# A recurrence on 64x64 products: the second head in the opposite half of the partitions, and a running sum kept on TensorE

## The chip, the cores and the metric

One NeuronCore of one Trainium2 chip runs the whole program. The metric is the device time of one execution in microseconds (us). Engines are named as the profile names them: PE (TensorE), PEld (its weight loads), DVE (VectorE), ACT (ScalarE), POOL (GpSimd), SP (SyncE).

## The reference, cut to what matters

The program is one inference step of a two-layer decoder. The change is inside the first layer's RWKV-7 recurrence, for 512 prompt rows and 16 heads of 64 channels:

```python
def wkv7_scan(r, w, k, v, a, b, s0):
    def step(s, inp):
        r_t, w_t, k_t, v_t, a_t, b_t = inp
        sa = jnp.einsum('bhij,bhj->bhi', s, a_t)
        s = s * w_t[:, :, None, :] + sa[..., None] * b_t[:, :, None, :] + v_t[..., None] * k_t[:, :, None, :]
        return s, jnp.einsum('bhij,bhj->bhi', s, r_t)
```

## The kernel before, in words

All arithmetic is f32. The 512 rows are cut into 8 chunks of 64 rows, the 16 heads into 8 pairs. Within a chunk the recurrence is written as products of 64x64 matrices, among them the inverse of a triangular matrix. A pair has 16 such units: q (0 to 3) counts pairs of chunks, h is the head, r says which chunk of its pair. A unit lies in the 64 partitions `hs(r)`, that is 0 to 63 or 64 to 127.

The pairs are pipelined over iterations `it` from -1 to 9, each of 8 stages `s`. Iteration `it` prepares pair a = it+1, inverts the matrices of pair b = it, applies them for pair c = it-1 and finishes pair d = it-2. The instruction order of each engine is written out by hand in `pe_rwkv`, `act_rwkv` and `dve_rwkv`; every engine works its list in order, and semaphores tie them together. Iteration -1 (`pe_first_pair`) prepares the first pair between the products of the projections (L649). In iterations 1 to 6 all four pairs are at work; iteration 0 has no pair c, iterations 7 and 8 prepare nothing, and iteration 8 inverts nothing.

What the steps of the prediction touch:

- `pe_inverse`, stages 0 to 3: with U (upper) and Lp (lower) it squares both (L1223, L1224), forms Ak times V (L1226, stage 0 alone) and Lp times T (L1228, stages 1 to 3). That is 48, 48, 32 and 16 products. ACT copies U, Lp and AV out of PSUM (L1243 to L1246), DVE adds the product to T (L1256) and makes the first T, U plus the identity, at L1453. Stages 4 to 7 work at 16 and 32 rows (L1217, L1230, L1232).
- `pe_post`: T times AV (L1277, 16 products of 128 columns), copied to WU by ACT (L1339); then L1285, L1287 and L1289 (48 products), L1295, and in stage 3 L1303 with L1304 (32 products).
- `pe_prep_in` (L1135, L1136) runs twice in stage 0; its second half waits until ACT has read the first half's banks (L1375, L1376).
- `pe_second` and `pe_first` transpose the token rows of pair a: V and AR in stage 3 (L1159, 16 transposes), BK in stage 4 (L1093, 16). ACT copies them out (L1396, L1397, then L1400, L1401), and the products L1165 wait for the last copy (`tok_ev`), since they write the same two banks.
- In stage 1 DVE takes At and DB from PSUM (L1351, L1354) and goes on with pair a (L1423 to L1431); L1085 of stage 2 waits for L1431. In stage 6 L1105 waits for ACT's L1469.
- `pe_chunk` (L1324) with DVE's L1331 is the chain over the 8 chunks, two steps a stage. L666 works on the conditioning vectors, 16 records of weights that SP loads.

A product of 64 rows of weights with 64 columns of weights uses one quadrant of the array: its rows are the partitions that it reads, its columns the partitions that it writes. Where reading and writing are both `hs(r)`, only two of the four quadrants are used. This is so at L1223 to L1228, L1277, L1303 and L1304:

```python
mm = pe.matmul(bank[1][p, i], Lp[p, h, q], Tt[p, h, q], start=True, stop=True)
```

At L1285 to L1289, L1165, L1099 and L1232 the reading and the writing half are chosen apart, and all four quadrants are used. In the trace every f32 product is two records and every transpose is one; a record's shape is given as rows*columns of the weights.

Of the kernel before, what the change touches and what calls it, by code (L numbers as in the profile page):

```python
# [75 lines left out]
def allocate(nc, ctx, io):  # L76
# [106 lines left out]
    B.WU = sb(st, "WU", [128, NQ, 2, 2, HD])  # L183
# [3 lines left out]
    B.Y0 = sb(st, "Y0", [128, NQ, 2, HD])  # L187
# [7 lines left out]
    B.UVm = B.WU[:, 0:2].rearrange("p q h k j -> p (q h k) j")  # L195
# [656 lines left out]
TILES4 = [(h, r) for h in range(2) for r in range(2)]  # L852

# [59 lines left out]
def pe_rwkv(pe, B):  # L913
# [158 lines left out]
def pe_first(pe, B, a, c, d, s):  # L1072
# [14 lines left out]
    if prep and s == 4:  # L1087
        pe.wait_ge(S("tok_ev"), 2 * a + 1)
        pe.wait_ge(S("prep_dve"), 6 * a + 6)
        for i in range(2):  # L1090
            for q in range(NQ):
                for h in range(2):
                    mm = pe.transpose(bank[5 + h][:, at(NQ * i + q)], B.BK[hs(h), i, at(q, 128)], ident[hs(h), hs(h)])  # L1093
                    if (i, q) == (1, NQ - 1):
                        mm.then_inc(S("tok_mm"), 1)
    if prep and s == 5:
        pe.wait_ge(S("gram_ev"), 3 * a + 1)
        for q, h, r in UNITS4:
            mm = pe.matmul(bank[5 + h][hs(r), at(q, 128)], B.BK[hs(h), 0, chunk(q, r)], B.AR[a % 2][hs(h), :, chunk(q, r)], start=True, stop=True)  # L1099
# [49 lines left out]
def pe_second(pe, B, a, b, c, d, s):  # L1149
# [3 lines left out]
    if prep and s == 3:  # L1153
        pe.wait_ge(S("prep_dve"), 6 * a + 4)
        pe.wait_ge(S("prep_dve"), 6 * a + 5)
        for i, src in enumerate([B.rkv[2][:, a], B.AR[a % 2][:, 0]]):
            for q in range(NQ):
                for h in range(2):
                    mm = pe.transpose(bank[5 + h][:, at(NQ * i + q)], src[hs(h), at(q, 128)], ident[hs(h), hs(h)])  # L1159
                    if (i, q) == (1, NQ - 1):  # L1160
                        mm.then_inc(S("tok_mm"), 1)
    if prep and s == 4:
        pe.wait_ge(S("tok_ev"), 2 * a + 2)
        for q, h, r in UNITS4:
            mm = pe.matmul(bank[5 + h][hs(r), at(q, 128)], B.BK[hs(h), 1, chunk(q, r)], B.AR[a % 2][hs(h), :, chunk(q, r)], start=True, stop=True)  # L1165
            if q == NQ - 1:
                mm.then_inc(S("gram_mm"), 1)
# [31 lines left out]

def pe_inverse(pe, B, b, s):  # L1200
    S, bank = B.sem, B.bank
    U, L, Lp, Tt, X, Ti = B.U, B.L, B.Lp, B.Tt[b % 2], B.X, B.Ti
    if s == 0:
        pe.wait_ge(S("gram_ev"), 3 * (b + 1))
        pe.wait_ge(S("tok_ev"), 2 * (b + 1))
        if b >= 1:
            pe.wait_ge(S("inv_dve"), 7 * b)
    else:
        if s in (1, 2, 3):
            pe.wait_ge(S("inv_act"), 5 * b + s)  # L1210
        if s in (5, 7):
            pe.wait_ge(S("inv_act"), 5 * b + (s + 3) // 2)
        if s >= 2:
            pe.wait_ge(S("inv_dve"), 7 * b + s - 1)
# [3 lines left out]
    for q, h, r in UNITS4:  # L1218
        p, i = hs(r), at(h * NQ + q)
        turned, n = hs(q % 2), 2 * h + q // 2  # L1220
        if s <= 2:
            if s < 2:
                pe.matmul(bank[0][p, i], Lp[p, h, q], U[p, h, q], start=True, stop=True)  # L1223
            mm = pe.matmul(bank[2][p, i], U[p, h, q], Lp[p, h, q], start=True, stop=True)  # L1224
        if s == 0:
            mm = pe.matmul(bank[1][p, i], B.Ak[p, h, q], B.tokV[b % 2][p, q, hs(h)], start=True, stop=True)  # L1226
        if s in (1, 2, 3):
            mm = pe.matmul(bank[1][p, i], Lp[p, h, q], Tt[p, h, q], start=True, stop=True)  # L1228
        if s in (4, 6):
            mm = pe.matmul(bank[1 + r][turned, at(n)], L[p, h, q], Tt[p, h, q], start=True, stop=True)  # L1230
        if s in (5, 7):
# [5 lines left out]
def act_inverse(act, B, b, s):  # L1237
    S, bank = B.sem, B.bank
    flat = lambda t: t.rearrange("p h q t -> p (h q t)")
    if s in (0, 1, 2, 4, 6):  # L1240
        act.wait_ge(S("inv_mm"), 16 * b + 2 * s + 2)
        if s < 2:
            act.activation(flat(B.U[:]), bank[0], ACT.Copy)  # L1243
        if s == 0:
            act.activation(B.AV[b % 2][:, :, :, 1, :], bank[1].rearrange("p (h q i) -> p q h i", h=2, q=NQ), ACT.Copy)
        act.activation(flat(B.Lp[:]) if s <= 2 else B.Ti.rearrange("p n r t -> p (n r t)"), bank[2 if s <= 2 else 0], ACT.Copy).then_inc(S("inv_act"), 1)  # L1246


def dve_inverse(dve, B, b, s):
    S, bank = B.sem, B.bank  # L1250
    quad = lambda i: bank[i].rearrange("p (h q t) -> p h q t", h=2, q=NQ)
    Tt = B.Tt[b % 2]
    if s:
        dve.wait_ge(S("inv_mm"), 16 * b + 2 * s + 2)
    if s in (1, 2, 3):
        dve.tensor_tensor(Tt[:], quad(1), Tt[:], ALU.add).then_inc(S("inv_dve"), 1)  # L1256
    if s in (4, 6):
        m = B.offu[16 if s == 4 else 32]
        dve.tensor_tensor(B.X, B.ps[:, 1:3, 0:256].rearrange("p r (n t) -> p r n t", n=NQ),
                          m[:].unsqueeze(1).unsqueeze(1).to_broadcast([128, 2, NQ, CH]), ALU.mult).then_inc(S("inv_dve"), 1)  # L1260
    if s in (5, 7):
        T2 = Tt[:].rearrange("p h (n q) t -> p q (h n) t", q=2)
        dve.tensor_tensor(T2, B.ps[:, 1:3, 0:256].rearrange("p q (n t) -> p q n t", n=NQ), T2, ALU.add).then_inc(S("inv_dve"), 1)


def pe_post(pe, B, c, s):
    S, bank = B.sem, B.bank
    x = c % 2
    if s == 0:
        pe.wait_ge(S("inv_dve"), 7 * (c + 1))  # L1270
        pe.wait_ge(S("inv_act"), 5 * c + 1)
# [3 lines left out]
        for q, h, r in UNITS4:  # L1275
            n = 2 * q + h
            mm = pe.matmul(bank[3 + n // 4][hs(r), at(n % 4, 128)], B.Tt[x][hs(r), h, q], B.AV[x][hs(r), q, h].rearrange("s k j -> s (k j)"),  # L1277
                           start=True, stop=True)
            if n == 7:
                mm.then_inc(S("post_mm"), 1)  # L1280
# [2310 lines left out]
```

## Time and profile before

| | us |
|---|---|
| three runs | 1834.39, 1826.50, 1822.44 |
| median of the three | 1826.5 |
| profiled execution, first to last instruction | 1824.3 |
| iteration 3 in it, from the first product of stage 0 to the next one's | 43.4 |

The profiled execution's own time is listed only as this span; what lies around it is taken as the 2.2 us to the median. The recurrence with iterations -1 to 9 runs from about 205 to 640 us in it. Iteration 3 (385.97 to 429.40 us) stands for iterations 1 to 6. Times in the trace are counted from the span's start.

### The profile page before, as it was taken

How to read it: one execution, taken by the hardware profiler on the slowest of the kernel's cores; microseconds unless marked ns; L12 is line 12 of the kernel's file. 1: busy time of each engine (PE TensorE's matmuls, PEld its weight loads, DVE VectorE, ACT ScalarE, POOL GpSimd, SP SyncE). 2: the span in 40 equal slices, each digit the busy share in tenths (PEclk: the TensorE clock that was granted, in tenths of full speed). 3: DMA queues.
4: the chain of work that ended last, by engine and by line, in shares of the span. 5: the costliest groups of instructions: out<-in, count | busy, mean ns of one | idle time of the engine just before them, and what ended most of it. 6: DMA issues, size and time to landing. Idle time of an engine off the chain costs nothing.

```text
span 1824.3 us, 53901 instructions
## 1 busy us (share of the span) xinstructions
PE 1708.8 (94%) x23793; PEld 1366.5 (75%) x23793; DVE 652.9 (36%) x1688; ACT 521.7 (29%) x1337; POOL 148.4 (8%) x219
## 2 busy tenths in 40 slices
PE   5999999999998898999999999999999989999996
PEld 3877777777776576999987764687776777999984
DVE  4341115777775333111112500313886241111114
ACT  3112213333332113111112400313998131111113
POOL 2111100000000002000000100000332002000002
PEclk8999999999999998999999999998999989999998
DMA  8665846333444588999999795355000389999944
GB/s 321 205 228 202 274 122 193 108 108 109 123 115 146 161 224 330 414 416 417 418 396 231 206 240 144 120 141 138 2 2 2 102 339 354 415 415 418 418 175 176
DMA packets 195433, 413.66 MB, mean 227 GB/s; under 512 B 53702, under 2 KB 135330, under 8 KB 186722
## 3 DMA queue, kind: packets, MB, share of 16 engines
q1 hardware_dynamic: 176434, 358.08, 57.0%
q0 software_dynamic: 11040, 39.85, 6.0%
q10 hardware_dynamic: 7760, 12.79, 1.9%
q8 instruction: 160, 2.62, 0.6%
q14 instruction: 39, 0.32, 0.1%
HBM read 356.97 MB, written 57.91 MB: 227 GB/s over the span
## 4 chain that ended last, share of the span: by engine, by line
PE 43%; issue 8%; ACT 5%; DVE 3%; DMA 1%; POOL 1%; DVEq 0%; another core or an unknown queue 0%; ACTq 0%; SPq 0%; POOLq 0%
PE bank L2089 12%; PE bank L2084 6%; PE bank L2102 5%; PE bank L2108 4%; PE bank L1792 3%; PE bank L3010 3%; PE bank L3157 1%; ACT region_a L3258 1%; ACT region_a L3268 1%; POOL x_slots L1913 1%; PE bank L3121 1%; PE bank L2938 1%; PE bank L2076 1%; ACT kvtok L3258 1%; PE bank L2120 1%
## 5 line engine op out<-in xcount | busy, mean ns | idle before, releaser
L2084 PE MATMUL bank<-wg,slot_x 128*32 128x384 f32 x1056 | 119.3, 492 | 1.7 <-issue 0.9
L2089 PE MATMUL bank<-wg,slot_x 128*32 128x128 f32 x1056 | 120.8, 275 | 0.0
L2089 PE MATMUL bank<-wu,slot_x 128*32 128x128 f32 x1056 | 119.6, 273 | 0.4 <-issue 0.4
L2089 PEld LDWEIGHTS bank<-wg,slot_x 128*32 128x32 f32 x1056 | 116.2, 111 | 3.0 <-issue 0.5
L2084 PE MATMUL bank<-wu,slot_x 128*32 128x384 f32 x1056 | 118.2, 488 | 0.0
L2089 PEld LDWEIGHTS bank<-wu,slot_x 128*32 128x32 f32 x1056 | 113.5, 110 | 0.9 <-issue 0.9
L649 PE MATMUL bank<-xm,wp 128*128 128x272 f32 x480 | 113.8, 395 | 0.1
L2108 PE MATMUL bank<-wd,actT 128*32 128x256 f32 (+1 forms) x640 | 107.3, 326 | 0.0
L2102 PE MATMUL bank<-wd,actT 128*32 128x384 f32 x960 | 106.7, 486 | 0.0
L649 PEld LDWEIGHTS bank<-xm,wp 128*128 128x128 f32 x480 | 90.1, 190 | 21.2 <-issue 2.7
L2550 DVE COPY actT<-bank 128x192 f32<-128x192 f32 x30 | 10.7, 358 | 225.3 <-PE bank L2120 225.3
L2321 ACT ACTIVATE ys<-bank 128x384 f32<-128x384 f32 x32 | 15.7, 490 | 261.0 <-PE bank L2108 261.0
L2887 PE MATMUL bank<-region_a,fT 128*128 128x512 f32 x192 | 82.7, 593 | 0.0
L2108 PEld LDWEIGHTS bank<-wd,actT 128*32 128x32 f32 x640 | 70.1, 110 | 16.7
L2544 DVE TENSOR_TENSOR act<-bank,act 128x384 f32<-128x384 f32 x32 | 17.8, 558 | 156.8 <-PE bank L2089 156.8
L2887 PEld LDWEIGHTS bank<-region_a,fT 128*128 128x128 f32 x192 | 36.4, 190 | 45.7 <-issue 45.7
L1224 PE MATMUL bank<-Lp,U 64*64 64x64 f32 x768 | 63.4, 220 | 0.0
L1224 PEld LDWEIGHTS bank<-Lp,U 64*64 64x64 f32 x768 | 61.0, 136 | 0.4 <-issue 0.4
L3289 POOL TENSOR_SCALAR region_a<-region_a 128x128 f32<-128x128 f32 (+3 forms) x48 | 35.0, 728 | 320.0 <-DVE region_a L3434 320.0
L657 ACT ACTIVATE rkv<-bank 128x272 f32<-128x272 f32 x48 | 18.9, 397 | 147.0 <-PE bank L649 138.3
L649 PE MATMUL bank<-rkv,wp 128*128 128x272 f32 x256 | 60.2, 394 | 0.0
L3010 PE MATMUL bank<-fT,region_a 128*128 128x272 f32 x256 | 58.9, 393 | 0.0
(678 smaller groups left out, 3990.1 us busy)
## 6 DMA issues: line engine op xcount, KB each, us to landing
wg<-in_moe_w_gate_dram SPq DMA_DIRECT2D x22, 2048.0 KB, 17.2
wu<-in_moe_w_up_dram SPq DMA_DIRECT2D x22, 2048.0 KB, 17.4
wd<-in_moe_w_down_dram SPq DMA_DIRECT2D x22, 2048.0 KB, 17.9
xT<-in_ada_w_dram SPq DMA_DIRECT2D x40, 1024.0 KB, 5.3
w<-in_moe_w_gate_dram SPq DMA_DIRECT2D x10, 2048.0 KB, 16.9
fT<-in_moe_w_up_dram SPq DMA_DIRECT2D x10, 2048.0 KB, 16.5
gall<-in_moe_w_down_dram SPq DMA_DIRECT2D x10, 2048.0 KB, 17.6
wp<-in_rwkv_w_rkv_dram SPq DMA_DIRECT2D x24, 512.0 KB, 4.3
```

What stands on the lines that cost most here:

```text
L649: mm = pe.matmul(B.bank[rkv_bank(n)][:, 0:HALF], B.wp[g % WP][:, k, :], B.xm[g // KT][:, k, half(h)], start=k == 0, stop=k == KT - 1)
L657: act.activation(B.rkv[g // KT][:, g % KT, half(h)], B.bank[rkv_bank(n)][:, 0:HALF], ACT.Copy).then_inc(S("rkv_ev"), 1)
L1224: mm = pe.matmul(bank[2][p, i], U[p, h, q], Lp[p, h, q], start=True, stop=True)
L1792: mm = pe.matmul(B.bank[out_bank(q)][:, 0:HALF], w[k], x[:, k, half(h)], start=k == 0, stop=k == KT - 1)
L2084: mm = pe.matmul(ps[32 * j:32 * j + 32, 0:GW], x[:, k, 32 * j:32 * j + 32], w[:, k, 0:GW], start=k == 0, stop=k == KT - 1)
L2089: mm = pe.matmul(ps[96:128, q * 128:(q + 1) * 128], x[:, kk, 32 * q:32 * q + 32], w[:, kk, GW:FF], start=kk == 0, stop=kk == KT - 1)
L2102: mm = pe.matmul(bank[4 + b][32 * j:32 * j + 32, 0:384], act_piece(a, k, j), w[:, k, b * 384:(b + 1) * 384], start=k == 0, stop=k == 3)
L2108: mm = pe.matmul(bank[4 + b2][96:128, at:at + n], act_piece(a, k, q), w[:, k, col:col + n], start=k == 0, stop=k == 3)
L2887: mm = pe.matmul(bank[4 + n % 4], B.fT[:, k, cols(t)], B.wkv[:, k, c * 512:(c + 1) * 512], start=k == 0, stop=k == KT - 1)
L3010: mm = pe.matmul(bank[n % 8][:, 0:HALF], B.wq[j % 2][:, k, :], B.fT[:, k, half(h)], start=k == 0, stop=k == KT - 1)
L3258: act.activation(dst, src, ACT.Copy).then_inc(S("pt_ev"), 1)
L3289: return eng.tensor_scalar(v, v, B.sm[u % NSC][:, h:h + 1], B.gates[:, i, g:g + 1], ALU.mult, ALU.mult)
```

## The change

- Head 1's units lie in the opposite half: where head 0 has chunk r in half r, head 1 reads half p and writes half `p ^ h`, so the two heads' products use all four quadrants. The tiles whose rows must lie swapped (tokV, tokk, tokb, Ak, Rk, Rb, WU, Y0 of head 1) are made so.
- To make them, the transposes of V and BK for head 1 become two of 64 columns each, one written as a transpose, one as a product with the identity (`pe_turned_swapped`); head 0 keeps a transpose of 128 columns (`pe_turned`). AR's transposes stay.
- T is no longer added on DVE: PSUM sums an identity product with T (`pe_total_kept`) and Lp times T (`pe_total_added`), and ACT copies T out. Stage 0 does the same with U and the identity. This adds 80 products a pair (32, 16, 16, 16 in stages 0 to 3), so that stages 0 to 3 have 64, 64, 48 and 48, with Ak times V now in stage 3.
- Products that would write the same bank and half from both row halves are kept apart by a wait of PE for its own earlier products.
- Stage 3 of pairs b and c is interleaved in `pe_third`.
- DVE loses L1256 (three times a pair) and L1453; ACT gains four copies a pair.

```diff
+def pe_turned(pe, B, row, h, q, n, last):
+
+    mm = pe.transpose(B.bank[5 + h][:, at(n)], row[hs(h), at(q, 128)], B.ident[hs(h), hs(h)])
...
+def pe_turned_swapped(pe, B, row, q, n, last):
+
+    m0 = pe.transpose(B.bank[6][hs(0), at(n)], row[hs(1), chunk(q, 1)], B.ident[hs(1), hs(1)])
+    m1 = pe.matmul(B.bank[6][hs(1), at(n)], row[hs(1), chunk(q, 0)], B.ident[hs(1), hs(1)], start=True, stop=True)
...
-                for h in range(2):
-                    mm = pe.transpose(bank[5 + h][:, at(NQ * i + q)], B.BK[hs(h), i, at(q, 128)], ident[hs(h), hs(h)])
...
+                pe_turned(pe, B, B.BK[:, i], 0, q, NQ * i + q, (i, q) == (1, NQ - 1))
+                pe_turned_swapped(pe, B, B.BK[:, i], q, NQ * i + q, (i, q) == (1, NQ - 1))
...
+        for q in range(NQ):
+            pe_turned(pe, B, B.rkv[2][:, a], 0, q, q, False)
+            pe_turned_swapped(pe, B, B.rkv[2][:, a], q, q, False)
+        for q in range(NQ):
+            for h in range(2):
+                pe_turned(pe, B, B.AR[a % 2][:, 0], h, q, NQ + q, q == NQ - 1)
...
+def pe_total_kept(pe, B, b, s, h, q, p):
+    kept = B.Tt[b % 2] if s else B.U
+    return pe.matmul(B.bank[1 + h][hs(p ^ h), at(q)], B.id64[hs(p)], kept[hs(p), h, q], start=True, stop=False)
...
+def pe_third(pe, B, b, c):
...
+    if post:
+        pe.wait_ge(S("post_dve"), 3 * c + 2)
+        pe_chunk(pe, B, c, 1)
+    if inverse:
+        pe.wait_ge(S("inv_act"), 6 * b + 3)
+    pe_rows_beside(pe, B, b, c, 0)
+    if inverse:
+        for q in (2, 3):
+            for h, p in TILES4:
+                pe_total_kept(pe, B, b, 3, h, q, p)
+            for h, p in TILES4:
+                mm = pe_total_added(pe, B, b, 3, h, q, p)
+                if (q, h) == (3, 1):
+                    mm.then_inc(S("inv_mm"), 1)
+    if post:
+        pe.wait_ge(S("post_mm"), 20 * c + 14)
+    pe_rows_beside(pe, B, b, c, 1)
...
+def pe_rows_beside(pe, B, b, c, h):
...
+            if post:
+                pe.matmul(B.bank[4][hs(p ^ h), at(NQ * h + q)], B.Rk[x][hs(p), h, q], B.tokV[x][hs(p), q, hs(h)], start=True, stop=False)
+            if inverse and q < 2:
+                pe_values(pe, B, b, g, 2 * q, p)
+            elif inverse:
+                pe_total_kept(pe, B, b, 3, g, q - 2, p)
...
+    def upper(h, q, p):
+        return pe.matmul(bank[0][hs(p ^ h), at(NQ * h + q)], Lp[hs(p), h, q], U[hs(p), h, q], start=True, stop=True)
+
+    def lower(h, q, p):
+        return pe.matmul(bank[1 + h][hs(p ^ h), at(NQ + q)], U[hs(p), h, q], Lp[hs(p), h, q], start=True, stop=True)
...
+        for q in range(NQ):
+            for h, p in TILES4:
+                pe_total_kept(pe, B, b, s, h, q, p)
+            for h, p in TILES4:
+                mm = pe_total_added(pe, B, b, s, h, q, p)
...
+        if s < 2:
+            pe.wait_ge(S("inv_mm"), inv_count(b, s) - 4)
+            for q, p in CROSSED:
+                m0, m1 = lower(0, q, p), upper(1, q, p)
...
-    if s in (1, 2, 3):
-        dve.tensor_tensor(Tt[:], quad(1), Tt[:], ALU.add).then_inc(S("inv_dve"), 1)
...
+    if s < 4:
+        ins = act.activation(B.Tt[b % 2][:].rearrange("p h q t -> p h (q t)"), ps[:, 1:3, 0:256], ACT.Copy)
...
-        dve.tensor_tensor(n8(B.Tt[a % 2]), n8(B.U), m8(B.id64[:]), ALU.add)
```

PE in stages 3 and 4 of an iteration with all pairs, from the end of the sample products (XAR, UV) over the transposes of V (rkv) and AR to the chunk step (At) and stage 4, before:

```order
L1531 MATMUL bank<-UV,GT 64x64
L1159 MATMUL bank<-ident,rkv 128x64 x8
L1159 MATMUL bank<-ident,AR 128x64 x8
L1324 MATMUL bank<-STh,At 64x64 x2
L1217 MATMUL bank<-ident,Tt 128x128 x4
```

and of the change, the last of the four triples for V and what follows it:

```order
L858 MATMUL bank<-ident,rkv 128x64
L865 MATMUL bank<-ident,rkv 64x64
L866 MATMUL bank<-ident,rkv 64x64
L858 MATMUL bank<-ident,AR 128x64 x8
L1431 MATMUL bank<-STh,At 64x64 x2
L1337 MATMUL bank<-ident,Tt 128x128 x4
```

The eight transposes of V in a row became four triples, each of a 128-row output and two 64-row outputs; AR's eight stay together.

PE in stage 4, from the conditioning product L666 over the transposes of BK, the sample products and a chunk step to the first products of AR with BK, before:

```order
L666 MATMUL bank<-xT,cact 32x256 x8
L1093 MATMUL bank<-ident,BK 128x64 x16
L1530 MATMUL bank<-ident,XAR 64x64
L1531 MATMUL bank<-UV,GT 64x64
L1530 MATMUL bank<-ident,XAR 64x64
L1531 MATMUL bank<-UV,GT 64x64
L1324 MATMUL bank<-STh,At 64x64 x2
L1165 MATMUL bank<-AR,BK 64x128 x16
```

and of the change, the last of the eight triples and what follows it:

```order
L858 MATMUL bank<-ident,BK 128x64
L865 MATMUL bank<-ident,BK 64x64
L866 MATMUL bank<-ident,BK 64x64
L1635 MATMUL bank<-ident,XAR 64x64
L1636 MATMUL bank<-UV,GT 64x64
L1635 MATMUL bank<-ident,XAR 64x64
L1636 MATMUL bank<-UV,GT 64x64
L1431 MATMUL bank<-STh,At 64x64 x2
L1188 MATMUL bank<-AR,BK 64x128 x2
L1193 MATMUL bank<-AR,BK 64x64 x4
```

The 16 transposes of BK became eight such triples, and the products behind them are split by 64 columns for head 1.

ACT from the copies of inverse 0 to those of inverse 1, before (fT is sg and ta of the pair being prepared):

```order
L1243 ACTIVATE U<-bank 128x512
L1245 ACTIVATE AV<-bank 128x8x64
L1246 ACTIVATE Lp<-bank 128x512
L1375 ACTIVATE fT<-bank,half_cols 128x272
L1376 ACTIVATE fT<-bank,half_cols 128x272
L1375 ACTIVATE fT<-bank,half_cols 128x272
L1376 ACTIVATE fT<-bank,half_cols 128x272
L1339 ACTIVATE WU<-bank 128x1024
```

and of the change:

```order
L1355 ACTIVATE U<-bank 128x512
L1357 ACTIVATE Lp<-bank 128x512
L1359 ACTIVATE Tt<-bank 128x512
L1482 ACTIVATE fT<-bank,half_cols 128x272
L1483 ACTIVATE fT<-bank,half_cols 128x272
L1482 ACTIVATE fT<-bank,half_cols 128x272
L1483 ACTIVATE fT<-bank,half_cols 128x272
L1446 ACTIVATE WU<-bank 128x1024
```

Three copies still stand ahead of the tanh of pair a; the AV copy moved to stage 3, and T's took its place.

## Rows read from the trace of the kernel before

**Rows 1.** The page's first part: busy time, share of the span, instructions.
```profile
PE 1708.8 (94%) x23793; PEld 1366.5 (75%) x23793; DVE 652.9 (36%) x1688; ACT 521.7 (29%) x1337; POOL 148.4 (8%) x219
```

**Rows 2.** Stretches of PE: the first pair's preparation, then iteration 3 (length, busy, clock, DMA).
```profile
205.10:261.00 55.90, 55.90 (x425) 1.00 0.61 196
385.97:429.40 43.43, 39.88 (x1052) 1.00 0.38 113
```

**Rows 3.** Waits of PE in iteration 3: in us, times, longest.
```profile
PE bank L1105 <- ACT yt L1469: 1.5, 1, 1.5
PE bank L1085 <- DVE fT L1431: 1.1, 1, 1.1
```

**Rows 4.** Stretches of PE, iteration 3: inverse 0, L1277, inverse 1, inverse 2, L1303 with L1304.
```profile
385.97:388.82 2.85, 2.85 (x95) 1.00 0.21 34
389.63:391.33 1.70, 1.70 (x34) 1.00 0.90 183
393.63:396.40 2.77, 2.77 (x98) 1.00 0.02 6
...
399.12:400.88 1.76, 1.76 (x68) 1.00 0.00 0
...
405.15:407.06 1.91, 1.91 (x72) 1.00 0.00 0
```

**Rows 5.** Stretches of PE, iteration 3: L1285 to L1289, then L1165, then L1232.
```profile
396.58:397.92 1.34, 1.34 (x94) 1.00 0.00 0
...
412.64:413.47 0.83, 0.83 (x31) 1.00 0.87 252
413.56:414.03 0.47, 0.47 (x38) 1.00 0.91 357
```

**Rows 6.** Instructions of ACT in order, iteration 3, after inverse 0 (start, length).
```profile
389.08 0.60 ACT L1243 ACTIVATE U<-bank 128x512 f32<-128x512 f32 x1 [2.25 <-PE bank L1226]
...
390.89 0.51 ACT L1376 ACTIVATE fT<-bank,half_cols 128x272 f32<-128x272 f32 x1
```

**Rows 7.** DVE and PE in order, iteration 3, stages 1 and 2; then DVE's group L1256.
```profile
398.36 0.69 DVE L1351 TENSOR_TENSOR At<-bank,id 128x512 f32<-128x512 f32 x1 [0.84 <-PE bank L1289]
...
401.98 0.72 DVE L1431 TENSOR_TENSOR fT<-bank,fT 128x544 f32<-128x544 f32 x1
...
402.75 0.50 PE L1085 MATMUL bank<-BK,blk_ones 128*128 128x272 f32 x1 [1.08 <-DVE fT L1431]
...
L1256 DVE TENSOR_TENSOR Tt<-bank,Tt 128x512 f32<-128x512 f32 x3 | 2.1, 692 | 0.6 <-PE bank L1228 0.4
```

**Rows 8.** PE in order at three places where the shape of the weights changes.
```profile
15.34 0.27 PE L391 MATMUL bank<-ident,vs 64*128 64x64 f32 x1
...
15.55 0.33 PE L391 MATMUL bank<-ident,vs 128*128 128x128 f32 x1
...
418.35 0.46 PE L1177 MATMUL bank<-ident,yt 64*128 64x64 f32 x8
418.75 0.25 PE L1181 MATMUL bank<-ident,yt 64*64 64x32 f32 x2
...
428.65 0.60 PE L1196 MATMUL bank<-ident,STs 128*64 128x128 f32 x4
429.08 0.38 PE L676 MATMUL bank<-ident,xT 128*128 128x128 f32 x2
```

**Rows 9.** Stretch of PE, iteration 3: the 16 transposes L1093.
```profile
410.72:411.20 0.48, 0.48 (x18) 1.00 0.00 0
```

**Rows 10.** PE in order, iteration 3: the first records of L1165.
```profile
412.64 0.34 PE L1165 MATMUL bank<-AR,BK 64*64 64x128 f32 x4 [0.23 <-ACT tokb L1401]
```

**Rows 11.** Stretches of all engines, iteration 0: a lower clock, then inverse 1.
```profile
269.92:273.33 3.41, 3.41 (x54) 2.54 (x47) 2.22 (x6) 0.61 (x1) 0.00 (x0) 0.50 0.29 49
271.00:275.01 4.01, 4.01 (x99) 4.01 (x96) 1.21 (x5) 0.00 (x0) 0.00 (x0) 0.71 0.67 203
```

**Rows 12.** Waits of PE in iteration 0.
```profile
PE bank L666 <- DMA xT<-in_ada_w_dram: 1.1, 2, 0.7
```

More of the change, by code:

```diff
@@ L852, with inv_count @@
 TILES4 = [(h, r) for h in range(2) for r in range(2)]
+CROSSED = [(q, p) for q in range(NQ) for p in range(2)]
+def pe_turned(pe, B, row, h, q, n, last):
+    mm = pe.transpose(B.bank[5 + h][:, at(n)], row[hs(h), at(q, 128)], B.ident[hs(h), hs(h)])
+    if last:
+        mm.then_inc(B.sem("tok_mm"), 1)
+def pe_turned_swapped(pe, B, row, q, n, last):
+    m0 = pe.transpose(B.bank[6][hs(0), at(n)], row[hs(1), chunk(q, 1)], B.ident[hs(1), hs(1)])
+    m1 = pe.matmul(B.bank[6][hs(1), at(n)], row[hs(1), chunk(q, 0)], B.ident[hs(1), hs(1)], start=True, stop=True)
+    if last:
+        m0.then_inc(B.sem("tok_mm"), 1)
+        m1.then_inc(B.sem("tok_mm"), 1)
+def inv_count(b, s):
+    return 28 * b + (6 * s + 6 if s < 2 else 4 * s + 8 if s < 4 else 2 * s + 14)
 def hs(h):
@@ L1155, in pe_second @@
         pe.wait_ge(S("prep_dve"), 6 * a + 5)
[L1156 to L1161, printed above, removed]
+        for q in range(NQ):
[4 more added lines that the diff above has]
+                pe_turned(pe, B, B.AR[a % 2][:, 0], h, q, NQ + q, q == NQ - 1)
     if prep and s == 4:
         pe.wait_ge(S("tok_ev"), 2 * a + 2)
[L1164 to L1167, printed above, removed]
+        for q in range(NQ):
+            for r in range(2):
+                mm = pe.matmul(bank[5][hs(r), at(q, 128)], B.BK[hs(0), 1, chunk(q, r)], B.AR[a % 2][hs(0), :, chunk(q, r)], start=True, stop=True)
+                if q == NQ - 1:
+                    mm.then_inc(S("gram_mm"), 1)
+            for k in range(2):
+                for r in range(2):
+                    mm = pe.matmul(bank[6][hs(r ^ k), at(2 * q + k)], B.BK[hs(1), 1, chunk(q, r)], B.AR[a % 2][hs(1), k, chunk(q, r)], start=True, stop=True)
+                    if (q, k) == (NQ - 1, 1):
+                        mm.then_inc(S("gram_mm"), 1)
     if 0 <= d < PAIRS and s == 5:
@@ new lines, in pe_rows_beside @@
+def pe_rows_beside(pe, B, b, c, h):
+    S = B.sem
+    inverse, post = 0 <= b < PAIRS, 0 <= c < PAIRS
+    x, g = c % 2, 1 - h
+    for q in range(NQ):
+        for p in range(2):
+            if post:
[4 more added lines that the diff above has]
+                pe_total_kept(pe, B, b, 3, g, q - 2, p)
+        for p in range(2):
+            if post:
+                mm = pe.matmul(B.bank[4][hs(p ^ h), at(NQ * h + q)], B.Rb[x][hs(p), h, q], B.WU[hs(p), h, q, 1], start=False, stop=True)
+                if q == NQ - 1:
+                    mm.then_inc(S("post_mm"), 1)
+            if inverse and q < 2:
+                pe_values(pe, B, b, g, 2 * q + 1, p)
+            elif inverse:
+                mm = pe_total_added(pe, B, b, 3, g, q - 2, p)
+                if q == NQ - 1 and g == 0:
+                    mm.then_inc(S("inv_mm"), 1)
@@ L1274, in pe_post @@
         pe.wait_ge(S("ada_ev"), late_vector(c) + 1)
[L1275 to L1280, printed above, removed]
+        for q, p in CROSSED:
+            for h in range(2):
+                mm = pe.matmul(bank[3 + h][hs(p ^ h), at(q, 128)], B.Tt[x][hs(p), h, q], B.AV[x][hs(p), q, h].rearrange("s k j -> s (k j)"),
+                               start=True, stop=True)
+                if q == NQ - 1:
+                    mm.then_inc(S("post_mm"), 1)
     if s == 1:
```

149 lines of the change are left out of this document (78 added, 71 removed).

## The prediction

> **What bounds the kernel now.** I read the page first. PE is busy for 94% of the span [rows 1], but its ends are modelled, so that says little. Then the view of stretches: iteration 3 takes 43.43 us, in which PE is busy for 39.9; while the first pair is prepared, from 205 to 261 us, PE is busy for 55.9 of 55.9 us [rows 2]. Third, the waits of PE in iteration 3. The two long ones are 1.5 us for ACT before L1105 and 1.1 us for DVE before L1085 [rows 3]; the others are 0.3 or less. So PE's own list, with its order and its record spacing, is the pace of the recurrence, and a few short chains over ACT and DVE add to it. What follows the recurrence (output projection, router, experts) is started by its end, so I carry a shift at its end over to the end of the run one to one.
>
> The spacing of PE's records is the next thing to see. Two records make a product. Inverse 0 has 96 records in 2.85 us, inverse 1 96 in 2.77, inverse 2 64 in 1.76, L1303 with L1304 64 in 1.91: 28 to 30 ns a record on two quadrants. L1277 (128 columns) has 32 in 1.70 us: 53 ns [rows 4]. (The view's counts differ by a few, as it counts what is under way at an edge; mine are from the code.) On four quadrants it is half: L1285 to L1289 show 94 records in 1.34 us, 14.3 ns; L1232 32 in 0.47, 14.7; L1165, at 128 columns, 32 in 0.83, 26 ns [rows 5]. So the doubling that the change is after is in this trace already, on other lines.
>
> The Trainium skill ("TensorE: Matmul & The Clock Gate", Back-to-back issue gap) speaks against that: it puts a floor of about 25 ns under the spacing of matmuls of 1 to 64 columns. By that rule, an estimate, the 448 records of a pair's four inverse stages would take 11.2 us where 288 now take about 8.3, and the sum below would be about 5 us worse in each iteration. The trace disagrees, with its 14.3 ns [rows 5], and I leave the rule out of the sum.
>
> **The change, part by part (one full iteration, 1 to 6).** All as PE's time up to a point in its list, after minus before.
>
> Stage 0: 64 products, 128 records at 14.6 ns, 1.87 us instead of 2.85: -0.98. L1277 goes from 1.70 to 0.83: -0.87. But the second half of the preparation behind it waits for ACT's L1376, and ACT still makes three copies first. From PE's last record of inverse 0 (388.82) to the end of L1376 (390.89 + 0.51) are 2.58 us [rows 4, 6]; that stays. PE would come there 1.8 us earlier than now and finds ACT done only 1.05 earlier. So stage 0 gives -1.05, and L1277's gain is mostly a new wait of 0.7 us.
>
> Stage 1: 128 records, 1.87 instead of 2.77: -0.90, sum -1.95. L1285 to L1289 keep their rate. ACT's third copy here delays its exponentials by half a us; DVE needs them only behind L1085. In stages 0 and 1 PE now waits once for its own first products, with the last 16 products queued behind and ACT waiting for those; the 64 records between (0.93 us) cover it.
>
> Stage 2: 96 records, 1.40 instead of 1.76. But L1085 waits for L1431, which ends 4.34 us after L1351 started (398.36 to 402.70), and L1351 starts when L1289 is through [rows 7]. That chain is DVE's own work without a gap, and no L1256 lies in it. So the 0.36 us goes into the wait, which grows from 1.1 to 1.5; sum still -1.95.
>
> Stage 3: 80 products, 160 records at 14.6 ns, 2.34 us. Before, L1228's 32 records at 29 ns and rows L1303, L1304: 0.93 + 1.91 = 2.84. That is -0.50, sum -2.45. The wait for PE's own products has 32 other records (0.47 us) as cover; the latency of a record is 0.22 us. I price it at zero, and at 0.3 us if the cover fails.
>
> Transposes: here the change costs. Before, 16 transposes of one shape follow each other in 0.48 us [rows 9]. After, each q is a triple: one record of 64*128, one transpose of 64 columns, one product with the identity (two records of 64*64). Where the weights' shape changes, the array drains. A single 64*128 record at 15.34 us is followed by the next shape at 15.55, 0.20 us later. After a run of records whose weights were loaded ahead it is less: the last of L1177's eight starts at 418.59 (its end, 418.81, less 0.22), and L1181 at 418.75, so 0.15 us [rows 8]. A counter-row: 128*64 transposes run into 128*128 ones at their own spacing, four records from 428.65 to 429.08, 0.11 us each [rows 8]. So a transpose's column count may not matter, but each triple still has one change into the product and one out of it. A triple then takes 0.20 (change) + 0.11 (two records in one quadrant, one after the other, as in the counter-row) + 0.15 (change) = 0.46 us. Bounds: 0.52 if every change costs 0.20; 0.12 if none costs anything (two pairs of records at 58 ns in a quadrant). I take 0.46, as the nearest rows are those with 64 rows of weights.
>
> V: four triples and AR's eight, 1.84 + 0.30 instead of 0.48: +1.65, sum -0.8. BK: eight triples, 7 x 0.46 + 0.31 = 3.53 to the last record instead of 0.48: +3.05, sum +2.25. Behind BK nothing absorbs it: its last record starts at 411.20, ACT copies tokk and tokb, and L1165 starts at 412.64, waiting for the second [rows 9, 10]. Those 1.44 us stay. The chunk step between them, which now waits for DVE, is covered then. Splitting head 1's products of 128 columns into two of 64 costs 0.05 more: +2.3 us an iteration.
>
> Nothing behind L1165 changes on PE. ACT's four copies of T and AV more than before lie where it idles or behind other copies (inverse 3's copy of T has 2.8 us of PE work before L1217 needs it). DVE loses three L1256 of 0.69 us and L1453, 2.8 us in all [rows 7], but the waits of PE for DVE [rows 3] are chains without them, so I price that at zero; at most, were DVE the pace, it is 2.8 us an iteration.
>
> **The sum.** Iterations 1 to 6: 6 x 2.3 = +13.8. Iteration -1: only the transposes, on a PE that never waits [rows 2]: +1.65 + 3.05 = +4.7. Iteration 0 has nothing of pair c: -1.0 - 0.9 - 0.4; stage 3 alone has 64 of its 96 records still on two quadrants, +1.4; transposes +4.7; its 1.1 us of waiting for the weights of L666 [rows 12] takes some of this up: +2.7. Iteration 7 has no transposes: -1.0 - 0.9 - 0.9 - 0.4 - 0.5, of which I count 3.3. Iteration 8: L1277, -0.8, and a wait between the two halves of the rows, +0.3. Together +17.4 us. On the profiled execution's 1824.3 us that gives 1841.7, and with the 2.2 us from there to the median of the runs 1844.
>
> **Rivals.**
>
> 1. Shape changes cost nothing in these triples, and the change ends faster. For it: the counter-row [rows 8]. Against: L1177 to L1181 and L391, both with 64 rows of weights. With 0.12 us a triple V costs +0.2 and BK +0.5: -1.7 an iteration, -10 for six, +0.7 for iteration -1, about -0.3 for iteration 0, -3.8 for 7 and 8: -13 us, 1813. It takes over below 0.27 us a triple, where an iteration breaks even. The Trainium skill ("TensorEngine Tiling (Array Packing)", Key Properties) says that a change of tiling mode drains TensorE; the 0.15 and 0.20 us agree, the 128*64 row does not.
>
> 2. The clock falls. In iteration 0 a stretch of 3.41 us shows 0.50 granted, the lower level of 1.2 GHz, after PE had waited for ACT and then run small products; inverse 1 took 4.01 us there instead of 2.77 [rows 4, 11]. The BK triples with the wait for ACT behind them make 5 us in which PE works little, in iterations 0 to 6. Against: the waits of 1.1 to 1.5 us now leave the clock at 1.00 [rows 2]. Price: seven falls of 1.24 us, +9: 1853; from one fall in two iterations on, the slowdown passes 1%.
>
> 3. DVE sets the pace after all, and its 2.8 us come back in each of seven iterations: -20, 1824. Against: it is idle before L1351, waiting 0.84 us for PE [rows 7].
>
> **How the numbers follow.** A measurement of this kernel can tell about 1%, 18 us, from no change. My forecast gets 0.60; its own range, from a triple of 0.41 to 0.52 and small misses at the waits, is 1835 to 1853, so of it 0.33 is within 1% and 0.27 slower. Rival 1 gets 0.15 (0.04 faster, 0.11 same), rival 2 0.20 (0.02 same, 0.18 slower), rival 3 and the rest 0.05 (0.04 faster, 0.01 same). That is 0.08 faster, 0.47 same, 0.45 slower. The range 1816 to 1862 leaves out most of rival 1 and the far end of rival 2.
>
> **What would show it.** Right: the records of the four inverse stages at 14 to 15 ns; L865 about 0.2 us or L866 after it that much behind, and the eight BK triples in 3.5 us; L1085 still waiting 1.5 us for DVE; a wait of 0.7 us before the second half of the preparation; iterations of 45.7 us. Wrong: triples of 0.3 us or less (rival 1), a granted clock under 1.00 in the recurrence (rival 2), or the waits of PE for DVE gone (rival 3).

## The result and the profile after

The changed kernel takes 1898.8 us (median of 4 runs, 1894.9 to 1905.7) beside 1826.5 us before: 1.038 times as long, 95% interval 1.035 to 1.042. The forecast was 1844, its range ended at 1862. The loss is 72 us where I had 17.

First the page of the changed kernel; the last row is the queue that brings instructions (packets, MB, share).

```profile
span 1903.9 us, 57077 instructions
...
PE 1753.0 (92%) x25393; PEld 1384.5 (73%) x25393; DVE 633.3 (33%) x1656; ACT 538.2 (28%) x1369; POOL 148.6 (8%) x219
...
q8 instruction: 173, 2.83, 0.6%
```

PE has 1600 records more than in [rows 1], each with its weight load, and a smaller busy share of a longer span. So it now waits, or runs slower, somewhere. The view of stretches of PE tells where: iterations 3 and 4, then 200 to 700 us, which holds nearly all of the recurrence (length, busy, granted clock, DMA share, GB/s).

```profile
413.45:465.64 52.19, 46.63 (x1253) 0.87 0.31 94
465.64:516.85 51.21, 42.65 (x1253) 0.97 0.32 96
200.00:700.00 500.00, 432.65 (x10465) 0.93 0.39 120
```

These iterations are 8.8 and 7.8 us longer than the 43.43 of [rows 2], where I had forecast 2.3. They lose their time differently. In iteration 3 PE is idle for 5.6 us, beside 3.6 in the kernel before [rows 2], but works at a mean clock of 0.87. Iteration 4 is at 0.97, but PE is idle for 8.6 us. The waits of PE in the two iterations (us, times, longest), iteration 3 first:

```profile
PE bank L1127 <- ACT yt L1574: 1.6, 1, 1.6
PE bank L1109 <- DVE fT L1538: 1.3, 1, 1.3
PE bank L1269 <- issue: 0.9, 1, 0.9
PE bank L1157 <- ACT fT L1483: 0.8, 1, 0.8
```

```profile
PE bank L1403 <- issue: 1.3, 1, 1.3
PE bank L866 <- issue: 1.3, 1, 1.3
PE bank L1230 <- issue: 1.0, 1, 1.0
PE bank L1393 <- issue: 0.9, 1, 0.9
...
PE bank L1235 <- issue: 0.7, 1, 0.7
PE bank L1109 <- DVE fT L1538: 0.6, 1, 0.6
```

L1127 and L1109 are the L1105 and L1085 of [rows 3], with about the waits I had expected. The wait before L1157 is the 0.8 us for ACT's tanh that I had forecast at 0.7. The rows "<- issue" are new: PE stands still and waits for nothing that the profile shows. Between 200 and 700 us they add up to 27.9 us in 27 stalls; in the same stretch of the kernel before they are two, 1.2 us. The instructions of PE in order show one of them in the middle of a run of products that depend on nothing new:

```profile
475.88 0.33 PE L1401 MATMUL bank<-tokb,WU 64*64 64x64 f32 x8
476.00 0.33 PE L1403 MATMUL bank<-tokV,tokk 64*64 64x64 f32 x7
477.66 0.27 PE L1403 MATMUL bank<-tokV,tokk 64*64 64x64 f32 x1 [1.33 <-issue]
477.66 0.38 PE L1405 MATMUL bank<-WU,tokb 64*64 64x64 f32 x8
```

Seven records of L1403, then nothing for 1.3 us, then the eighth. A semaphore can't do that, as there is none between them. The stalls of this iteration have a regular place. Three stretches of PE, from the end of the stall before L1230 to the next one's start, then on from the one above, and from the one before L1235 to the one before L866:

```profile
474.20:477.65 3.45, 2.13 (x128) 1.00 0.02 5
477.66:481.39 3.73, 3.05 (x128) 1.00 0.02 4
481.40:489.00 7.60, 5.76 (x255) 1.00 0.02 4
```

128, 128 and 255 records lie between them, over products of different lines.

The other loss is the clock. Three stretches of PE in iteration 3, all at 0.50, the lower level of 1.2 GHz:

```profile
420.50:423.91 3.41, 3.41 (x141) 0.50 0.02 5
437.57:440.98 3.41, 3.41 (x54) 0.50 0.00 0
444.39:451.22 6.83, 6.30 (x117) 0.50 0.28 111
```

The first comes after the wait before L1157, the second after the V triples. The third begins inside the B and K triples (441.61 to 445.49 us) and lasts over the wait for ACT behind them. The 0.93 from 200 to 700 us means (1 - 0.93) x 2 x 500 = 70 us at half speed, in 15 falls. The kernel before has one there, the 3.41 us of [rows 11]:

```profile
200.00:700.00 500.00, 457.11 (x9205) 1.00 0.51 157
```

The triples themselves, in order:

```profile
441.61 0.27 PE L858 MATMUL bank<-ident,BK 64*128 64x64 f32 x1
441.61 0.24 PE L865 MATMUL bank<-ident,BK 64*64 64x64 f32 x1
441.81 0.32 PE L866 MATMUL bank<-ident,BK 64*64 64x64 f32 x2
442.06 0.27 PE L858 MATMUL bank<-ident,BK 64*128 64x64 f32 x1
```

From one triple to the next 0.45 us, 0.20 of it ahead of the product: the forecast's 0.46.

### The profile page after: what moved, and what is told of

It is laid out like the page before. It is cut to its first block, busy times and chain, and to the rows that moved or that the text cites. A ratio compares the mean times of both kernels' runs of the same rounds, so it can differ in the third digit from the quotient of the medians.

```text
span 1903.9 us, 57077 instructions
## 1 busy us (share of the span) xinstructions
PE 1753.0 (92%) x25393; PEld 1384.5 (73%) x25393; DVE 633.3 (33%) x1656; ACT 538.2 (28%) x1369; POOL 148.6 (8%) x219
## 4 chain that ended last, share of the span: by engine, by line
PE 41%; issue 7%; ACT 5%; DVE 3%; DMA 2%; POOL 1%; DVEq 0%; ACTq 0%; SPq 0%; POOLq 0%
PE bank L2194 11%; PE bank L2189 6%; PE bank L2207 5%; PE bank L2213 4%; PE bank L1897 3%; PE bank L3115 3%; ACT region_a L3373 1%; ACT region_a L3363 1%; PE bank L3262 1%; PE bank L2305 1%; POOL x_slots L2018 1%; PE bank L3226 1%; ACT kvtok L3363 1%; PE bank L3043 1%; PE bank L2181 1%
## 5 line engine op out<-in xcount | busy, mean ns | idle before, releaser
L666 PE MATMUL bank<-xT,cact 128*32 128x256 f32 x768 | 60.5, 441 | 5.0 <-DMA xT<-in_kv_ada_w_dram 5.0
L2189 PE MATMUL bank<-w,slot_x 128*32 128x384 f32 x480 | 54.7, 486 | 3.6 <-issue 3.6
```

Source lines behind the costliest of these rows:

```text
L666: mm = pe.matmul(bank[32 * q:32 * q + 32, 0:256], B.cact[:, at, :], weights[:, k, q * 256:(q + 1) * 256], start=at == 0, stop=at == KT - 1)
L2189: mm = pe.matmul(ps[32 * j:32 * j + 32, 0:GW], x[:, k, 32 * j:32 * j + 32], w[:, k, 0:GW], start=k == 0, stop=k == KT - 1)
```

## The experiments

Two theories stood against each other. S: the alternation of transposes and products is the larger part, by its own time and by the clock that falls behind it. F: PE can't get its instructions as fast as four quadrants eat them, and the stalls "<- issue" are that. A third point was ScalarE's wait in stage 0 (A). The times below have a ratio to the kernel before, with its interval, measured beside it; its median was 1826.6 us beside the first four kernels, 1827.8 beside the next three and 1829.5 beside the last three.

### e1_streams: the supply of instructions by itself

```diff
             pe.wait_ge(S("x_loaded"), 32)
+            for n in range(512):
+                pe_stream_two(pe, B, n)
+            for n in range(512):
+                pe_stream_four(pe, B, n)
+            for n in range(128):
+                pe_stream_wide(pe, B, n)
+            for n in range(512):
+                pe_stream_two(pe, B, n)
...
+def pe_stream_four(pe, B, n):
+    h, p = n // 2 % 2, n % 2
+    pe.matmul(B.bank[2 * h + p][hs(p ^ h), at(n // 4 % 4)], B.ident[hs(p), hs(p)], B.ident[hs(p), hs(p)], start=True, stop=True)
```

> The changed kernel with four streams of TensorE products of the identity on itself put ahead of its first transposes, with no wait inside: 1024 records of 64x64 products on two quadrants, 1024 on all four, 256 records on four quadrants with 256 columns each (as many columns as the stream before, a quarter of the instructions), 1024 on two again. Theory F (TensorE's instructions arrive in blocks of 256, 128 records with their weight loads, and a block takes some 3.5 us to arrive while the engine runs): the two-quadrant streams run at 28 to 30 ns a record without gaps (29 to 31 us each); the four-quadrant stream runs at 14.6 ns in pieces of 128 records with a gap of 1.0 to 1.8 us between pieces, 26 to 30 us in all; the wide stream has no gap and takes 15 us. Rival R (the gaps of the changed kernel come from its data, its PSUM banks or the load on the DMA engines, not from the count of instructions): the four-quadrant stream runs through at 14.6 ns a record, 15 us, and as long as the wide one.

The kernel took 2006.6 us in its one run, 108 us more than the changed kernel; the streams take 111 (10.57 to 121.41 us). The last three of them as stretches of PE: four quadrants, the wide products, two quadrants again.

```profile
50.17:77.78 27.61, 16.64 (x1030) 1.00 0.02 4
77.79:91.60 13.81, 13.81 (x269) 1.00 0.01 4
91.60:121.41 29.81, 29.81 (x1027) 1.00 0.02 4
```

1024 records on four quadrants take 27.6 us, hardly less than 29.8 on two, though PE is busy for only 16.6 of them. As many columns in a quarter of the instructions take 13.8. In order, the stream on four quadrants looks like this:

```profile
56.28 0.93 PE L871 MATMUL bank<-ident 64*64 64x64 f32 x52
58.87 2.09 PE L871 MATMUL bank<-ident 64*64 64x64 f32 x128 [1.65 <-issue]
62.60 2.09 PE L871 MATMUL bank<-ident 64*64 64x64 f32 x128 [1.65 <-issue]
```

Exactly 128 records between two stalls, 3.73 us from one to the next, which is just what 128 records on two quadrants take (29.1 ns each). The seven stalls of the stream are 1.4 to 1.9 us. The page of this kernel shows the same number from the other side:

```profile
span 2004.8 us, 63733 instructions
...
q8 instruction: 199, 3.26, 0.7%
```

63733 - 57077 = 6656 instructions more than the changed kernel, 199 - 173 = 26 packets more on the instruction queue: 256 a packet, 128 products' records with their weight loads. So PE's instructions come in blocks of 256, and on four quadrants it is done with a block before the next is there. No data, no semaphore and no load on the DMA engines (share 0.02) has a part in it. Theory F holds for a stream, and the 128 and 255 records above put the stalls of the changed kernel at the same places. The transfer of a block is not what takes the time. In the stream on four quadrants one queue alone is at work (packets, MB, share of 16 engines):

```profile
q8 instruction: 7, 0.11, 1.8%
```

1.8% of 16 engines' 27.61 us is 8 us for 7 packets, 1.1 us each.

The first stream on two quadrants was not as expected: 39.5 us with three stalls (0.7, 2.3 and 2.3 us), where 29 to 31 without any had been expected. It ran while the program's first loads landed:

```profile
24.02:30.23 6.21, 3.95 (x136) 1.00 1.02 403
```

This is one block: with the DMA engines full (share 1.02), 6.2 us for 128 records. So here even two quadrants outrun the supply. The same stream with idle DMA engines has no stall; that their load is the reason was not tried by itself.

### e2_grouped, e3_wide, e4_grouped_wide: each loss reduced alone, then both

Grouped (the loop of B and K; V the same way, behind AR's transposes):

```diff
                 pe_turned(pe, B, B.BK[:, i], 0, q, NQ * i + q, (i, q) == (1, NQ - 1))
-                pe_turned_swapped(pe, B, B.BK[:, i], q, NQ * i + q, (i, q) == (1, NQ - 1))
+        pe_turned_rest(pe, B, [(B.BK[:, i], q, NQ * i + q) for i in range(2) for q in range(NQ)], True)
...
+def pe_turned_rest(pe, B, parts, last):
+    for row, q, n in parts:
+        m0 = pe.transpose(B.bank[6][hs(0), at(n)], row[hs(1), chunk(q, 1)], B.ident[hs(1), hs(1)])
+    for row, q, n in parts:
+        m1 = pe.matmul(B.bank[6][hs(1), at(n)], row[hs(1), chunk(q, 0)], B.ident[hs(1), hs(1)], start=True, stop=True)
```

Wide (stage 3 the same way, within its rows):

```diff
-        for q in range(NQ):
-            for h, p in TILES4:
-                pe_total_kept(pe, B, b, s, h, q, p)
+        for h, p in TILES4:
+            pe_total_wide(pe, B, b, s, h, p)
...
+def pe_total_wide(pe, B, b, s, h, p):
+    kept = B.Tt[b % 2] if s else B.U
+    pe.matmul(B.bank[1 + h][hs(p ^ h), 0:256], B.id64[hs(p)], kept[hs(p), h].rearrange("p q t -> p (q t)"), start=True, stop=False)
```

> The changed kernel with the transposes of V, then of B and K, grouped: all that write 128 partitions first, then head 1's transposes, then head 1's identity products, so that each group changes from transposes to products once instead of 4 and 8 times. Theory S (the changes of kind and the falls of TensorE's clock behind these sparse stretches are the larger part of the loss): 10 changes fewer in each of 8 preparations at 0.35 us (0.46 us a triple less 0.11 us of work) are 28 us, and half of the 72 us of low clock goes too, up to 15 us more: 1850 to 1870 us, with at most 8 falls between 200 and 700 us. Theory F (the supply of instructions is the larger part): the stretches that were sparse no longer give the supply time to catch up, so part of the 28 us comes back as gaps: 1870 to 1890 us and more gaps than before the edit.

> The changed kernel with each identity product that keeps T done for the four chunks of a head and half at once, with 256 columns in place of four times 64 (the identity squared in stage 0 too): the same columns through TensorE, 120 records (240 instructions) an iteration fewer. Theory F (supply of instructions): 240 instructions less are 0.94 of a block of 3.5 us, so the gaps of some 4 us an iteration shrink by 1.5 to 3 us: 1875 to 1888 us. Theory S or any theory in which columns, banks or clock decide: within 5 us of the changed kernel's 1899 us.

> Both edits in one kernel. Theory F with S beside it: the supply has 240 instructions an iteration less to bring, so less of the grouping's 28 us comes back as gaps: 1832 to 1858 us, more than the sum of the two single gains by a few us. If the gaps have nothing to do with the count of instructions: the grouping's gain alone, the same time as with the grouping alone within 5 us.

Grouped: 1861.4 us, ratio 1.019 (1.014 to 1.023), 37 us faster than the changed kernel, within what S expected. Wide: 1874.4 us, 1.026 (1.021 to 1.030), 24 us faster, half a us beyond F's range and far from no change. Both: 1839.3 us, 1.0065 (1.004 to 1.009), 59 us faster, so the two gains of 37 and 24 nearly add up: the losses are two. I had thought that they would help each other, and they don't. The same stretch of PE, 200 to 700 us, in the three, in this order:

```profile
200.00:700.00 500.00, 430.43 (x10635) 0.97 0.45 135
```

```profile
200.00:700.00 500.00, 446.53 (x9580) 0.92 0.42 128
```

```profile
200.00:700.00 500.00, 443.19 (x9784) 0.98 0.48 148
```

The clock follows the alternation (0.97 and 0.98 where it is grouped, 0.92 where it isn't), and the stalls follow the count of instructions. Summed over their rows in the waits from 200 to 700 us, the stalls "<- issue" are 28.9 us (31 of them) with the grouping, as many as the 27.9 of the changed kernel, and 8.6 us (11) with the wide products, which have the same columns. The falls of the clock are 6 with the grouping, beside 15.

### e5_before_changes: the alternation without the four quadrants

```diff
                 for h in range(2):
+                    if h == 1:
+                        pe.matmul(bank[6][hs(1), at(NQ * i + q)], B.BK[hs(1), i, at(q, 64)], ident[hs(1), hs(1)], start=True, stop=True)
                     mm = pe.transpose(bank[5 + h][:, at(NQ * i + q)], B.BK[hs(h), i, at(q, 128)], ident[hs(h), hs(h)])
```

> The kernel before, on two quadrants, with only the changed kernel's alternation added: ahead of each head 1 transpose of V, B and K one identity product into the place that the transpose then writes, so 12 more times a preparation goes transpose, product, transpose. Theory S (the alternation costs of itself, and the sparse stretch lets the clock fall): 12 times 0.35 us in 8 preparations is 33 us, and falls of the clock as in the changed kernel add 0 to 25 us: 1855 to 1885 us, with over 30 us of low clock between 200 and 700 us where the kernel before has 3. Theory F (supply) has no part here: no gaps at block boundaries beyond the one of the kernel before. If the falls of the clock need the four-quadrant streams beside the alternation: 1856 to 1864 us with under 10 us of low clock.

1883.9 us, ratio 1.029 (1.025 to 1.032): the 12 products a pair cost the kernel before 56 us. The stretch of PE from 200 to 700 us:

```profile
200.00:700.00 500.00, 461.26 (x9090) 0.95 0.40 123
```

PE is busy, stalls "<- issue" are 3.3 us in all, and the clock is 0.95: 50 us at half speed, in 12 falls. Its triples have the same spacing as the changed kernel's:

```profile
438.61 0.32 PE L1094 MATMUL bank<-ident,BK 64*64 64x64 f32 x2
438.86 0.28 PE L1095 MATMUL bank<-ident,BK 64*128 64x64 f32 x2
439.07 0.32 PE L1094 MATMUL bank<-ident,BK 64*64 64x64 f32 x2
```

0.46 us a triple, where two transposes of [rows 9] take 0.06: 0.40 more, and not the 0.35 of my expectation. 12 x 8 x 0.40 is 38 us; the other 18 are left for the clock, a remainder and no measurement of its own, but its 50 us at half speed can cost at most 25. Of the products that the change moved to four quadrants none is in this kernel, so the alternation alone lets the clock fall.

### e6_late_copy, e7_first_total, e8_first_swapped: stage 0

All three kernels stand on e4_grouped_wide, the one with both edits. The first moves ScalarE's copy of T in stage 0 behind the tanh of pair a:

```diff
                 act_prep_in(act, B, a)
+            if 0 <= b < PAIRS and s == 0:
+                act_first_total(act, B, b)
...
+def act_first_total(act, B, b):
+    act.activation(B.Tt[b % 2][:].rearrange("p h q t -> p h (q t)"), B.ps[:, 1:3, 0:256], ACT.Copy).then_inc(B.sem("inv_act"), 1)
```

> The kernel with both edits (1839 us), with ScalarE's copy of T in stage 0 moved behind the two pairs of tanh. Theory A (TensorE's wait of 1.1 us before the preparation's second pair of products is ScalarE's, which copies U, L' and T first): the wait falls to 0.3 to 0.6 us in 8 iterations, 4 to 6 us faster: 1832 to 1836 us. Rival: the wait only moves to the next one for ScalarE (the copy of WU or T in stage 1), no gain: 1837 to 1841 us.

1835.8 us, ratio 1.0037 (1.002 to 1.005), 3.5 us less than with both edits. The wait, called L1168 with both edits and L1170 here, over 4 iterations (380 to 560 us) in the two kernels:

```profile
PE bank L1168 <- ACT fT L1502: 3.3, 4, 0.8
```

```profile
PE bank L1170 <- ACT fT L1509: 1.4, 4, 0.3
```

So A is true of what the wait is for: it falls from 0.8 to 0.35 us a time. The gain lies in A's range, but as the intervals of the two ratios overlap, its size is not shown. The next two make T's first value on VectorE:

```diff
+        dve.drain()
+        U, Tt, i64 = B.U, B.Tt[a % 2], B.id64
+        dve.tensor_tensor(Tt[:, 0], U[:, 0], i64[:].unsqueeze(1).to_broadcast([128, NQ, CH]), ALU.add)
+        for k in range(2):
+            dve.tensor_tensor(Tt[hs(1 - k), 1], U[hs(k), 1], i64[hs(k)].unsqueeze(1).to_broadcast([HD, NQ, CH]), ALU.add)
```

> The kernel with both edits (1839 us), with T's first value U + I made by VectorE in the preparation, as in the kernel before, so that stage 0 has neither identity products of T nor a copy of T. Theories F and A: 16 records of 256 columns fewer (16 times 53 ns is 0.86 us) and the wait of 1.1 us down to about 0.3 us, less up to 0.4 us for TensorE's wait for its own first products, which loses its cover: 0.9 to 1.7 us in 7 to 8 iterations, 1826 to 1833 us. Rival: the own-product wait and a later ScalarE take it back: 1836 to 1842 us.

> As the kernel whose first T comes from VectorE, with head 1's T written into the other partition half by two additions of 64 partitions, as the crossed layout needs it (that kernel had left head 1's T in its own half, so left out this exchange). Two more VectorE instructions of about 0.4 us an iteration, in a place where VectorE has room: 1826 to 1833 us, within 4 us of it. Rival: VectorE's gram products become late and TensorE waits for them: 1833 to 1842 us.

The first of them, with one addition and without the exchange of head 1's halves that the crossed layout needs, takes 1828.9 us, ratio 1.0011 (0.999 to 1.003). The one shown here takes 1832.3 us, ratio 1.0010 (0.999 to 1.003): no difference from the kernel before. VectorE's two more additions cost nothing that can be seen, as the forecast had it for VectorE.

### e9_windows, e10_windows_wide_first: no alternation at all

Head 1's chunks can be exchanged by transposes alone: one of 128 columns that begins 64 columns off puts the second chunk of q in the lower half and the first chunk of q + 1 in the upper.

```diff
+def pe_turned_shifted(pe, B, row, n, last):
+    w, i1 = hs(1), B.ident[hs(1), hs(1)]
+    pe.transpose(B.bank[6][:, at(n + 3)], row(-64)[w], i1)
+    for q in range(3):
+        pe.transpose(B.bank[6][:, at(n + q)], row(128 * q + 64)[w], i1)
+    mm = pe.transpose(B.bank[6][hs(0), at(n + 3)], row(448, 64)[w], i1)
...
+def tok(t, h, q, p):
+    return t[hs(p), (q - 1) % NQ if h and p else q, hs(h)]
```

> The changed kernel without any alternation: head 1's V, B and K are turned by whole transposes of 128 columns that begin 64 columns off, so that a window's first chunk lands in the lower half and the next one's in the upper (one slot on); no identity products, no change of kind inside a group; 5 transposes a row where before has 4. Theory S: all of 4.7 us an iteration of the alternation but 0.15 us comes back, 36 us in 8 preparations, and the falls of the clock that came behind it (72 us of low clock to 30 or less) give 15 to 25 us more; theory F: with the sparse stretch gone, 5 to 15 us come back as gaps at block boundaries: 1838 to 1858 us. If the alternation is not what lets the clock fall: 1860 to 1870 us, with over 50 us of low clock.

> All remedies in one kernel: whole shifted transposes (no alternation), T's identity products with 256 columns (fewer instructions), T's first value from VectorE into the swapped half. By S, A and F together: from 1829 us less the remaining grouped alternation, 3.1 us in 8 preparations or 25 us, plus up to 10 us that come back as gaps: 1800 to 1816 us, faster than both kernels. Rival: the supply gives back all of it, as TensorE only reaches the dense streams sooner: 1822 to 1830 us.

With the windows alone: 1843.4 us, ratio 1.0077 (1.005 to 1.010), 55 us faster than the changed kernel. The B and K transposes, iteration 3 and then 200 to 700 us of PE:

```profile
412.86:413.48 0.62, 0.62 (x20) 1.00 0.15 40
386.23:433.21 46.98, 39.18 (x1232) 0.96 0.34 105
...
200.00:700.00 500.00, 433.98 (x10552) 0.98 0.47 146
```

0.62 us for the group that took 3.9 in the changed kernel's iteration 3 (441.61 to 445.49 us, its end at the lower clock), and a clock of 0.98, 5 falls. But the stalls "<- issue" are all there: 29.8 us, 33 of them, and the kernel is still 14 us behind the kernel before. The two lines with most of them:

```profile
PE bank L1241 <- issue: 5.7, 7, 1.4
PE bank L1320 <- issue: 4.1, 5, 1.0
```

With all three remedies: 1820.7 us (median of 7 runs, 1808.2 to 1822.2), ratio 0.9949 (0.993 to 0.997). That is half a per cent faster than the kernel before and short of the 1800 to 1816 that I had expected. Iteration 3 and 200 to 700 us, in the fastest of the seven runs (1808.2 us):

```profile
380.42:421.92 41.50, 35.75 (x1096) 1.00 0.40 118
...
200.00:700.00 500.00, 440.59 (x9602) 0.99 0.53 165
```

The stalls are 11.1 us (16). The windows brought about 1.6 us an iteration over the grouped form (four iterations took 168.5 us here and 174.8 in e8_first_swapped) where I had counted 3.1; the two medians, 1832.3 and 1820.7, make 1.5 of it. One reason is in e8_first_swapped's grouped products, in order:

```profile
410.73 0.50 PE L868 MATMUL bank<-ident,rkv 64*64 64x64 f32 x5
411.07 0.22 PE L868 MATMUL bank<-ident,rkv 64*64 64x64 f32 x1
411.13 0.28 PE L868 MATMUL bank<-ident,rkv 64*64 64x64 f32 x2
```

Eight in 0.46 us: in a run they follow each other at 0.06 us, not at the 0.11 of a triple. With 24 such records an iteration that is 1.2 us less to win back.

## Why the prediction was wrong

Step by step, as the prediction put it:

- "128 records at 14.6 ns": this step failed. The rate is real: in the changed kernel 64 records of stage 0 take 0.93 us (413.96 to 414.89), 14.5 ns. But I had read it off 94 records between two waits [rows 5] and laid it over stages 0 to 3, where some 670 records follow each other with few waits between them. From one block of 128 to the next it is 27 ns (27.6 us for 1024), no better than the 28 to 30 of two quadrants [rows 4]. The stalls of 27.9 us are this term; the sum had no line for the supply, though the edit adds 200 records to an iteration, most of them identity products.
- The rule that I left out came nearer to the rate, by luck. The Trainium skill ("TensorE: Matmul & The Clock Gate", Back-to-back issue gap) has a floor of about 25 ns. For single records the trace contradicts it (14.5 ns), but over blocks it comes to 27, for another reason. The Trainium skill says of the supply ("Runtime: NRT & Kernel Launch", Instruction fetch mechanics) that instructions come in blocks of 256 and that fetching is mostly hidden, since they are issued more slowly than they arrive. The first agrees with the 6656 instructions and 26 packets; the second does not hold here, with 1.4 to 1.9 us of stall a block.
- Rival 2, the clock: its mechanism was right and its size and chance were not. I had seven falls of 1.24 us, 9 us in all, at 0.20. There are 15 falls with 70 us at half speed, which can cost up to 35. I had looked for them only behind the B and K triples; they come behind V's as well and behind the wait in stage 0, and some last twice as long. In e5_before_changes some 18 us are left for the clock, with the alternation alone. The alternation is not behind every fall: 5 of them, 24 us at half speed, are left in e9_windows, which has none.
- The triple of 0.46 us, with a change of shape on either side of the product: right to 0.01 us. Iteration -1, where PE only pays for it, was forecast at +4.7; inverse 0 behind it begins 5.3 us later (261.72 to 267.06 us), of which 0.7 were there ahead of the first triple (217.94 to 218.62 us).
- The wait of 0.7 us before the preparation's second half: 0.8. L1085's (now L1109's) 1.5: 1.3 in iteration 3, and 0.6 in iteration 4, where the stalls ahead of it have used it up.
- Inverse 0 was forecast at 1.87 us and takes 2.19 (413.45 to 415.64). The wait for PE's own products, priced at nothing, shows no pause: what stands behind it begins at 414.89 us, in the spacing of the records before. A pause of 0.16 us comes only eight products later (415.09 to 415.25 us), and from there to the stall before L1269 (434.69 us) are 640 records, five times 128: a block's end too. Another 0.15 us is the change of shape into the preparation (415.49 to 415.64 us).
- DVE's 2.8 us at zero: nothing speaks against it. The wait of L1109 for DVE is still there, and e8_first_swapped, which gives DVE the first T back, shows no loss.

What makes up the 72 us, by the runs: the alternation with its falls of the clock is 55 (the changed kernel against e9_windows; 56 by e5_before_changes), of which 38 are the triples and the rest, by subtraction, the clock. Of the triples' 38 the sum had 4.7 for each pair, that is all of it, set against gains of about 2.4 an iteration. So of the 55 us by which the forecast fell short, some 27 are the stalls and 18 the clock; the last 10 were not traced. What stays in e9_windows, +0.8%, is the balance of the gains of four quadrants, some 30 us of stalls, the falls that are left and the wait in stage 0. With fewer instructions and without that wait the sign turns (e10_windows_wide_first).

Open: one block takes 3.7 us with idle DMA engines, of which its transfer is 1.1. What the rest is, and whether it could be shortened, was not tried. Nor was it tried to take the clock's falls from the changed kernel and leave its triples.

## What to carry to other kernels

A rate read from a short run of PE's records holds only until the block of instructions is used up; for a longer one count instructions, 256 a block and 3.5 to 4 us a block in these traces (6.2 beside full DMA engines), and prefer one product with 256 columns to four with 64. In the stream, 64x64x64 products on four quadrants gained 2 us of 30 over two; a gain is to be expected only where the dense stretch is shorter than a block or has slower work in between. And don't alternate transposes and products: here the triples themselves cost 38 us, and the falls of the clock behind them some 18 more.

## What I had not expected of the hardware

- A stall of 1.4 to 1.9 us in PE's list without any wait, every 128 records of products on four quadrants: 3.5 to 4.0 us a block, with the DMA engines at a share of 0.02, though a block's transfer is 1.1 us.
- 6.2 us a block beside a DMA share of 1.02, where two quadrants stall as well.
- A granted clock of 0.95 from 200 to 700 us in a kernel in which PE is as busy as before (461 us of 500 beside 457), with nothing added but alternating transposes and products.
- The product in a triple has its two records 0.11 us apart; the same products in a run follow at 0.06 us.
